# Attention logits of two heads in the two halves of TensorE's rows, with quarters of convolution chunks between them

### Which function is being tuned?

```python
h = modulate(rms_norm(x, norm1_g[l]), sh1, sc1)
p = h @ w_in[l]
cb, cc, ch, q, k, v, fg = jnp.split(p, cuts, axis=-1)
y_conv = short_gated_conv(cb, cc, ch, conv_w[l])
q = rms_norm(q.reshape(B_, S_, ATT_HEADS, HEAD_DIM), q_norm_g[l])
k = rms_norm(k.reshape(B_, S_, ATT_HEADS, HEAD_DIM), k_norm_g[l])
log_f = jax.nn.log_sigmoid(fg + b_fgate[l])
# forgetting_attention, query blocks of 128 rows, keys up to the block's end:
logits = jnp.einsum('bqhd,bkhd->bhqk', q[:, st:en], k[:, :en]) * scale
logits = jnp.where(mask, logits + bias, -jnp.inf)   # bias: differences of cumsum(log_f)
p = jax.nn.softmax(logits, axis=-1)
outs.append(jnp.einsum('bqhk,bkhd->bqhd', p, v[:, :en]))
# then y = [y_conv, y_att] @ w_out, the residual, and peer_ffn
```

### What was edited?

The queries of a pair of heads share one tile without zeros (`q_pairs`). In each even step the logits of both heads are computed block by block, each head's product over its own 64 rows (partitions 0 to 63 and 64 to 127), into bank 2 for the one and bank 3 for the other. The mask is added by two products of 64 rows for each head; for these, copies of identity and mask with their halves exchanged are loaded by four small DMAs. After each block of logits comes a quarter of a convolution chunk. In odd steps, three quarters of a chunk come before the transposes and one between them. VectorE takes both heads' logits in the even step, ScalarE takes both heads' exponentials there, and the steps that hold a second chunk are 2 and 4 in place of 2 and 5. GpSimd's zeroing of the query tiles is gone.

```diff
@@ -160,7 +160,9 @@
 
         yhi = at("yhi", 0, [P, DK, T], F32R)
         ylo = at("ylo", 16, [P, DK, T], F32R)
-        q_of = [at(f"q_of{h}", (32, 34, 36, 38, 81.25, 101.25, 103.25, 105.25)[h], [P, T], F32) for h in range(HEADS)]
+        q_pairs = [at(f"q_pair{i}", 32 + 2 * i, [P, T], F32) for i in range(CT)]
+        identb_x = at("identb_x", 81.25, [P, P], BF16)
+        maskb_x = at("maskb_x", 81.5, [P, P], BF16)
         kn = at("kn", 40, [P, CT, T], F32)
         vt = at("vt", 48, [P, TT, T], F32)
         probs = [[at(f"probs{b}_{q}", 56 + 5 * b + q * (q + 1) / 4, [P, (q + 1) * P], F32) for q in range(TT)]
@@ -405,7 +407,7 @@
             return mod[:, part * DK + k:part * DK + k + 1]
 
 
-        before, twice = 2, (2, 5)
+        before, twice = 2, (2, 4)
 
         def step_chunks(h):
             first = before + h + sum(h > k for k in twice)
@@ -503,10 +505,14 @@
             sp.wait_ge(ada1_done, QUARTERS)
             sp.dma_start(wfg[:, :], w_fg).then_inc(wfg_in, 16)
             sp.dma_start(keys[:, :, :], sub_keys).then_inc(keys_in, 16)
+            sp.wait_ge(consts, 13)
+            for tile, other in ((identb, identb_x), (maskb, maskb_x)):
+                for b in range(2):
+                    sp.dma_start(other[b * HD:(b + 1) * HD, :], tile[(1 - b) * HD:(2 - b) * HD, :]).then_inc(halves_in, 16)
             def decay_load(h):
                 d = h % DECAY_RING
                 if h >= DECAY_RING:
-                    sp.wait_ge(logits_taken, 4 * (h - DECAY_RING + 1))
+                    sp.wait_ge(logits_taken, 8 * ((h - DECAY_RING) // 2 + 1))
                 sp.dma_start(decay[:, d, :], decay_dram[h:h + 1, :].to_broadcast([P, T])).then_inc(decay_in[d], 16)
 
             for c in range(2 * RING - 1, C_CONV + before + RING):
@@ -663,12 +669,6 @@
             pool.wait_ge(ada1_done, QUARTERS)
             pool.wait_ge(hfull_ready, DK)
             pool.wait_ge(lo_ready, 2 * RING)
-            for h in range(HEADS):
-                other = slice((1 - h % 2) * HD, (2 - h % 2) * HD)
-                if h >= 1:
-                    pool.wait_ge(zeros_ready, h)
-                g.memset(q_of[h][other, :], 0.0).then_inc(zeros_ready, 1)
-            pool.wait_ge(zeros_ready, HEADS)
             with pool.Fori(2, C_E // RING) as i:
                 for s in range(RING):
                     lo_part(i * RING + s, s)
@@ -828,20 +828,25 @@
                     split_front(C_CONV + step_chunks(h)[0] + 3)
                 if h == 1:
                     act.wait_ge(decay_stored, 16)
+                if h % 2 == 1:
+                    for n in chunks_to_take(h):
+                        conv_part(n)
                 if h >= 1:
                     for k in range(TT):
                         act.wait_ge(pt_done, 4 * (h - 1) + k + 1)
                         if h >= 3:
                             act.wait_ge(pv_done, (h - 1) // 2)
                         a.activation(probs_t[(h - 1) % 2][k][:, :], ps[:, 4 + k % 2, k * P:T], ACT.Copy).then_inc(pt_taken, 1)
-                if h < HEADS:
-                    act.wait_ge(max_ready, h + 1)
-                    for q in range(TT):
-                        pr = probs[h % 2][q]
-                        a.activation(pr[:, :], pr[:, :], ACT.Exp, bias=stat[:, h % 2, 1, q:q + 1],
-                                     accum_out=stat[:, h % 2, 2, q:q + 1]).then_inc(exp_ready, 1)
-                for n in chunks_to_take(h):
-                    conv_part(n)
+                if h < HEADS and h % 2 == 0:
+                    act.wait_ge(max_ready, h // 2 + 1)
+                    for b in range(2):
+                        for q in range(TT):
+                            pr = probs[b][q]
+                            a.activation(pr[:, :], pr[:, :], ACT.Exp, bias=stat[:, b, 1, q:q + 1],
+                                         accum_out=stat[:, b, 2, q:q + 1]).then_inc(exp_ready, 1)
+                if h % 2 == 0:
+                    for n in chunks_to_take(h):
+                        conv_part(n)
                 if h < HEADS:
                     for n in step_chunks(h)[1:]:
                         split_front(C_CONV + n + 3)
@@ -1133,7 +1138,7 @@
                     return
                 for b in range(2):
                     own = slice(b * HD, (b + 1) * HD)
-                    last = v.scalar_tensor_tensor(q_of[2 * i + b][own, :], ps[own, QK_BANKS[i % 4], :], gqs[own, :],
+                    last = v.scalar_tensor_tensor(q_pairs[i][own, :], ps[own, QK_BANKS[i % 4], :], gqs[own, :],
                                                   rstd[own, :], ALU.mult, ALU.mult)
                 last.then_inc(qk_ready, 1)
 
@@ -1186,18 +1191,23 @@
 
             for h in range(HEADS + 1):
                 b = h % 2
-                if h < HEADS:
-                    dve.wait_ge(decay_in[h % DECAY_RING], 16 * (h // DECAY_RING + 1))
+                if h < HEADS and b == 0:
+                    for own in (h, h + 1):
+                        dve.wait_ge(decay_in[own % DECAY_RING], 16 * (own // DECAY_RING + 1))
                     if h >= 2:
                         dve.wait_ge(pt_done, 4 * (h - 1))
                     for q in range(TT):
                         n = (q + 1) * P
-                        dve.wait_ge(logits_done, 4 * h + q + 1)
-                        v.tensor_tensor_reduce(out=probs[b][q][:, :], in0=ps[:, 2 + q % 2, 0:n], in1=decay[:, h % DECAY_RING, 0:n],
-                                               scale=1.0, scalar=LOWEST, op0=ALU.add, op1=ALU.max,
-                                               accum_out=stat[:, b, 0, q:q + 1]).then_inc(logits_taken, 1)
+                        if h >= 2:
+                            dve.wait_ge(pt_done, 4 * (h - 1) + q + 1)
+                        for m in range(2):
+                            dve.wait_ge(logits_done, 4 * h + 2 * q + m + 1)
+                            v.tensor_tensor_reduce(out=probs[m][q][:, :], in0=ps[:, 2 + m, 0:n],
+                                                   in1=decay[:, (h + m) % DECAY_RING, 0:n],
+                                                   scale=1.0, scalar=LOWEST, op0=ALU.add, op1=ALU.max,
+                                                   accum_out=stat[:, m, 0, q:q + 1]).then_inc(logits_taken, 1)
                     dve.drain()
-                    v.tensor_scalar(stat[:, b, 1, :], stat[:, b, 0, :], -1.0, None, ALU.mult).then_inc(max_ready, 1)
+                    v.tensor_scalar(stat[:, :, 1, :], stat[:, :, 0, :], -1.0, None, ALU.mult).then_inc(max_ready, 1)
                 if h >= 3 and h % 2 == 1:
                     heads_lo(h // 2 - 1)
                 for n in chunks_to_take(h):
@@ -1629,13 +1639,20 @@
                 if i >= 1:
                     head_squares(i - 1)
 
-            def logits(h, q):
+            def logits(pair, q):
+
                 n = (q + 1) * P
-                if 4 * h + q >= 2:
-                    pe.wait_ge(logits_taken, 4 * h + q - 1)
-                mm(ps[:, 2 + q % 2, 0:n], q_of[h][:, column(q)], kn[:, h // 2, 0:n], start=True, stop=False)
-                mm(ps[:, 2 + q % 2, column(q)], identb[:, :], maskb[:, :], start=False, stop=True)\
-                    .then_inc(logits_done, 1)
+                if 8 * pair + 2 * q >= 2:
+                    pe.wait_ge(logits_taken, 8 * pair + 2 * q)
+                own = [slice(b * HD, (b + 1) * HD) for b in range(2)]
+                for b in range(2):
+                    mm(ps[:, 2 + b, 0:n], q_pairs[pair][own[b], column(q)], kn[own[b], pair, 0:n],
+                       start=True, stop=False)
+                for turn, (one, mask) in enumerate(((identb, maskb), (identb_x, maskb_x))):
+                    for b in range(2):
+                        last = mm(ps[:, 2 + b, column(q)], one[own[b], :], mask[own[b], :], start=False, stop=turn == 1)
+                        if turn == 1:
+                            last.then_inc(logits_done, 1)
 
             def probs_transposed(h, k):
                 pe.wait_ge(probs_ready, h + 1)
@@ -1656,33 +1673,58 @@
                                   start=k == 0, stop=k == TT - 1)
                 last.then_inc(pv_done, 1)
 
+            def conv_piece(n, i):
+
+                c, out = C_CONV + n, ps[:, conv_bank(n), :]
+                if i == 0:
+                    if n >= before + 2:
+                        pe.wait_ge(*conv_taken(n - 2))
+                    pe.wait_ge(lo_ready, c + 1)
+                for k in (2 * i, 2 * i + 1):
+                    wh, wl = weights(c % RING, k)
+                    mm(out, wh, ahi[:, k, :], start=k == 0, stop=False)
+                    mm(out, wh, alo[:, k, :], start=False, stop=False)
+                    last = mm(out, wl, ahi[:, k, :], start=False, stop=k == DK - 1)
+                if i == TT - 1:
+                    last.then_inc(chunk_used, 1)
+
             def conv_chunk(n):
-                if n >= before + 2:
-                    pe.wait_ge(*conv_taken(n - 2))
```

(42 more changed lines are left out.)

### What does the profiler show before the change?

How to read it: one execution, slowest core, us unless ns; L and a number is a source line. 1 busy time by engine, 2 the same in 40 slices (tenths; PEclk the granted TensorE clock), 3 DMA queues, 4 the chain that set the end, 5 groups by cost and what they waited for, 6 DMA issues and landing times.

```text
span 1532.2 us, 23444 instructions
## 1 busy us (share of the span) xinstructions
PE 1497.5 (98%) x8064; PEld 1250.0 (82%) x8064; DVE 1313.7 (86%) x2335; ACT 722.8 (47%) x1113; POOL 1021.2 (67%) x732
## 2 busy tenths in 40 slices
PE   7998999999999999999999999999999999999998
PEld 5886668888888888888888888888888888888886
DVE  6496576688997999998979999999999999999997
ACT  4644442433455555555454445444444444444443
POOL 6642213333788777778867777777777777777770
PEclk8999999899999999999999999999999999999999
DMA  9334546422587889898988999999999999999994
GB/s 361 97 104 138 166 138 214 147 86 83 172 237 241 257 275 299 273 301 275 329 305 313 389 374 410 386 364 390 415 379 394 374 402 410 363 393 408 383 398 168
DMA packets 219588, 444.68 MB, mean 290 GB/s; under 512 B 22360, under 2 KB 128984, under 8 KB 219232
## 3 DMA queue, kind: packets, MB, share of 16 engines
q1 hardware_dynamic: 174432, 309.04, 57.6%
q0 software_dynamic: 45056, 134.38, 22.6%
HBM read 407.68 MB, written 35.67 MB: 289 GB/s over the span
## 4 chain that ended last, share of the span: by engine, by line
PE 54%; POOL 29%; issue 9%; DVE 4%; DMA 3%; ACT 1%; DVEq 0%; SPq 0%; ACTq 0%; POOLq 0%
POOL coef L687 15%; POOL rows L681 14%; PE ps L1753 7%; PE ps L1754 7%; PE ps L1755 7%; PE ps L1502 6%; PE ps L1503 5%; PE ps L1504 5%; PE ps L1767 2%; DMA ada<-w_ada 2%; PE ps L1818 2%; PE ps L1802 1%; PE ps L1805 1%; PE ps L1808 1%; PE ps L1636 1%
## 5 line engine op out<-in xcount | busy, mean ns | idle before, releaser
L639 POOL TENSOR_TENSOR wlo<-raw,whi 128x1024 fp32r<-128x1024 f32 x178 | 428.3, 2420 | 299.9 <-ACT whi L718 299.4
L1502 PE MATMUL ps<-ahi,whi 128*128 128x256 f32 (+1 forms) x1296 | 397.5, 307 | 3.8 <-DVE zbuf L1151 1.9
L1503 PE MATMUL ps<-alo,whi 128*128 128x256 f32 (+1 forms) x1296 | 395.5, 305 | 0.0
L1504 PE MATMUL ps<-ahi,wlo 128*128 128x256 f32 (+1 forms) x1296 | 395.4, 305 | 0.0
L687 POOL DMA_INDIRECT coef<-gelu_spill,coef_at x256 | 285.7, 1116 | 78.0 <-issue 78.0
L681 POOL DMA_INDIRECT rows<-w_stream,row_at x256 | 279.4, 1091 | 86.0 <-issue 77.7
L1435 DVE SCALAR_TENSOR_TENSOR ps<-rows,coef,ps 128x1024 f32<-128x1024 f32 x252 | 256.6, 1018 | 11.4 <-DMA rows<-w_stream,row_at 0.4
L1502 PEld LDWEIGHTS ps<-ahi,whi 128*128 128x128 f32 x1296 | 246.6, 190 | 20.3 <-DVE zbuf L1151 2.1
L1503 PEld LDWEIGHTS ps<-alo,whi 128*128 128x128 f32 x1296 | 246.8, 190 | 15.2
L718 ACT ACTIVATE whi<-raw 128x1024 fp32r<-128x1024 f32 x176 | 186.1, 1059 | 148.6 <-PE ps L1755 100.4
L1504 PEld LDWEIGHTS ps<-ahi,wlo 128*128 128x128 f32 x1296 | 246.7, 190 | 10.9
(11 more groups left out here) (251 smaller groups left out, 2330.2 us busy)
## 6 DMA issues: line engine op xcount, KB each, us to landing
raw<-w_stream SPq DMA_DIRECT2D x304, 512.0 KB, 5.5
values_in<-w_stream SPq DMA_DIRECT2D x128, 512.0 KB, 8.0
ada<-w_ada SPq DMA_DIRECT2D x32, 512.0 KB, 4.3
gelu_spill<-gout SPq DMA_DIRECT2D x64, 256.0 KB, 5.6
gate_spill<-gblock SPq DMA_DIRECT2D x8, 2048.0 KB, 10.8
gates<-gate_spill SPq DMA_DIRECT2D x32, 512.0 KB, 9.6
ada<-w_ada SPq DMA_DIRECT2D x32, 256.0 KB, 7.2
rows<-w_stream,row_at POOLq DMA_INDIRECT x256, 7.8
```

The lines of the kernel that those rows point to most:

```text
L639: g.tensor_tensor(wlo[:, s, :], raw[:, s, :], whi[:, s, :].bitcast(F32), ALU.subtract)\
L1502: mm(out, shi, mhi, start=n == 0, stop=False)
L1503: mm(out, shi, mlo, start=False, stop=False)
L1504: last = mm(out, slo, mhi, start=False, stop=n == len(pairs) - 1)
```

### How long did it take before?

| what | value |
| --- | --- |
| time, median of 3 runs | 1536.21 us (1533.54 to 1536.44) |
| profiled execution: its own time, its span | 1534.05 us, 1532.2 us |
| TensorE (PE) busy | 1497.5 us, 98% |
| VectorE (DVE) busy | 1313.7 us, 86% |
| ScalarE (ACT) busy | 722.8 us, 47% |
| GpSimd (POOL) busy | 1021.2 us, 67% |
| logits matmuls (L1636) | 64 records, from 118.6 to 217.7 us |

### What was expected?

The prediction took TensorE to bound the kernel where the change acts: 9.6 us from logits plus 4 us of covered waits minus 2.8 us of new waits gives 10.8 us off 1536.2, so 1525.4 us, range 1516 to 1535.

### Did it help?

The changed kernel takes 1555.2 us (median of 10 runs, 1545.89 to 1558.13) against 1536.39 us (10 runs beside it, 1533.54 to 1542.31). So the kernel became about 1% slower, where 0.7% faster was forecast. Its profiled execution took 1552.93 us.

What follows compares the result with a forecast made beforehand.

Steps and rivals of the forecast that it cites:

- TensorE bounds the kernel here: In the attention stage, where the change acts: TensorE's work sets the time, with eight heads' logits and masks taking 20.8 us.
- the logits' halved time, 9.6 us: TensorE's logits: overlapping halves of rows cut a pair from 5.2 to 2.8 us with masks, 9.6 us in all.
- the quarters of convolution cover waits, 4 us: Convolution quarters between blocks of logits fill TensorE's waits for VectorE and the lower clock behind them; 4 us won.
- the new wait for the odd heads' probabilities, 2.8 us: TensorE waits as odd heads' probabilities follow VectorE's even-step modulation sums and a convolution part; 0.7 us a pair lost.
- the sum: The forecast's total over the attention stage: 9.6 + 4 - 2.8 = 10.8 us off 1536.2 us.
- The way the prediction gave as the strongest to slower: In TensorE's logits: halves of rows do not overlap, masks cost 1.6 us, odd-head waits 10 us; 1544 us; slower 0.08.

### Why was the prediction wrong?

The main cause of the 1% is that the new order moves GpSimd's splits of the weights into a high and a low part onto VectorE instructions which then wait for them, in a stage whose period VectorE's chain of work sets. With GpSimd's splits in this stage cut to an eighth of their columns (the short splits, which leave out most of the low parts), the changed kernel went from 1.0100 to 1.0025 (1.0001 to 1.0049) of the time before; the same cut in the kernel before changed nothing (1.0001, 0.9979 to 1.0022). So about three quarters of the loss lie there, with an uncertainty of a third of the loss.

- **Failed: TensorE bounds the kernel here, so the logits' halved time, 9.6 us, comes off the path.** The halving itself is real: two heads' products of 512 columns took 0.96 us together where one head's took 0.91 us, and logits with masks fell from 22.5 to 14.5 us in the stage. The size, 8.0 us, is a little less than forecast, as an undisturbed pair takes 3.4 us (0.85 us of it for the masks) and not 2.8 us. But little or nothing of it reached the time in the new order: with this packing alone undone the stage took 123.0 us against 123.4 us, and the kernel 1.0076 (1.0047 to 1.0105) of the time before, no longer than with it. With the short splits, undoing it lengthened the stage from 115.7 to 117.5 us, and the kernel took 1.0044 (1.002 to 1.0067). The time of a busy TensorE was read as the period of the stage; its 98% was that of the whole span, and in this stage it stood idle for 10.1 of 111.9 us before the change already.
- **Failed: the quarters of convolution cover waits, 4 us.** TensorE's idle time in the stage rose from 10.1 to 22.3 us, and the convolution's products took 62.7 us in place of 56.4 us, about half of that at the lower clock behind the waits and most of the rest because they begin in more places. With the chunk whole behind the logits again the kernel took 1.0094 (1.0058 to 1.0131) of the time before, so, as far as the runs can tell, the quarters themselves are neither cause nor cure.
- **Misplaced: the new wait for the odd heads' probabilities, 2.8 us.** TensorE waited 1.2 us for probabilities, but 10.1 us for VectorE to take a pair's first logits and 6.9 us for ScalarE to free a convolution bank behind both heads' exponentials. The second is only where VectorE's delay shows: with ScalarE's copy put ahead of the exponentials these waits went, 8.2 us of waits for VectorE's convolution part stood there, and the kernel took 1.0117 (1.007 to 1.0163).
- **What the sum did not have: VectorE as the engine that paces the stage.** It waits for a block of logits, reduces it, waits for the exponentials, normalises, does the convolution's taps, sums tiles as they land, and only then takes the next pair. After the change the first logits of the second, third and fourth pair are taken at 145.2, 178.7 and 212.4 us, one pair each 33.6 us, while TensorE's own work in the 123.4 us of the stage is 101.1 us, slow matmuls included. VectorE's busy time and waits fill the stage nearly to the end: before, 70.8 us busy, 19.0 us of waits for logits, 10.2 for loads and 8.3 for exponentials; after, 77.1, 23.6, 10.2 and 7.1 us, and 2.8 us for the late modulation's products on TensorE. In that chain a tap of 752 ns became one of 1255 ns in the mean, and 9.3 us of such stretch were added (13.0 against 3.7 us).

The way the prediction gave as the strongest to slower, halves of rows that do not overlap, did not happen; its end, slower, did, by another way.

The rest, 0.25% of the time and 4 to 5 us of the stage (with the short splits 115.7 us, against 110.4 us in the old order with them and 111.9 us without), has no experiment that shows its cause. VectorE's waits tell where it lies: against the kernel before, the changed kernel with the short splits keeps VectorE 6.1 us less busy, but waiting 5.7 us longer for logits (24.7 against 19.0 us), 2.8 us longer for loads, and 3.6 us for the late modulation's products, for which it did not wait before. Taking the quarters out as well changed neither the stage (116.0 us) nor the time (1.0022, 1.0 to 1.0044) by anything that the runs can tell. The pair's joint turn, with both heads' softmax in one burst, is a likely source, but it was not tried by itself; nor were the second chunk's move from step 5 to step 4 and the order of the odd steps.

From the end of the attention to the end of the span the profiled executions took 1301.4 us before and 1308.7 us after; with the short splits this part took 1311.9 us in the old order, at an unchanged median, and 1311.0 us in the changed kernel, at a lower one. So that part of a single trace proves nothing.

### What carries over to other kernels?

A term belongs in the sum only when the trace shows that its engine's work, and not another engine's chain of waits, sets the period of the stage: measure the period between the same event of two rounds, and compare it with each engine's own work and waits. What is taken off one link of such a chain can come back as a wait at the next, here for loads. When an order changes, look also at what the helpers' instructions (here GpSimd's splits, released by the end of a chunk) will now lie beside. An engine at 67% can cost time by when it runs.

### What did the runs show of the hardware?

VectorE's instructions with both tensors in SBUF, and its scaling of one SBUF tensor, stood still during GpSimd's subtraction: two taps took 3.56 us in place of 1.58 us (130.14 us), with a split from 167.16 to 169.76 us, and four scalings took 3.40 us in place of 1.28 us, with a split from 134.39 to 136.87 us. Its reduction with one input in PSUM did not: its 384-column form took 0.56 us in the midst of a split (163.90 us, the split from 162.80 to 165.16 us), which is its mean throughout. The other way round, a split that began at 161.16 us, while a sum of tiles ran from 160.50 to 161.78 us, took 2.88 us in place of some 2.4 us. The Trainium skill, SBUF — State Buffer, "Summary: rules for kernel authors", says that VectorE and GpSimd run side by side except where VectorE is in a two-port mode or has two SBUF inputs while GpSimd reads SBUF, and that the later of the two then fully blocks; the trace agrees, with 2.0 us added to the two taps. Whether the scaling, which has one input in SBUF, ran in a two-port mode no trace shows.

Matmuls of 64 rows each in the two halves of the array ran together in fp32: 0.96 us for two against 0.91 us for one over 128 rows. The Trainium skill, TensorE: Matmul & The Clock Gate, "Why this matters for your kernels", says that small contractions in separate row groups run concurrently, and the trace agrees. The step from the last 64-row mask to the convolution's 128-row product took 0.15 us (185.29 to 185.44); from a 128-row mask to the same product, in the run with the packing undone, it took 0.03 us (both medians of 16).
